# Handing half of the weight-residual split of a hybrid block from VectorE to GpSimd

### What is the reference?

```python
h = rmsnorm(x, g_mix)
proj = h @ w_in                                  # seven groups of 1024 columns, and 16 more
y_lru = (rg_lru(causal_depthwise_conv(lru_x, conv_w, conv_b), ...) * gelu(lru_gate))
y_fox = forgetting_attention(q, k, v, cum_logf)  # 16 heads of 64
merged = sigmoid(gate_lru) * (y_lru @ w_lru_out) + sigmoid(gate_fox) * (y_fox @ w_fox_out)
x = x + merged @ w_o
x = x + moe_ffn(rmsnorm(x, g_ffn), ...)          # 32 experts, w_gate_up and w_down from HBM
return rmsnorm(x, g_final)
```

### Which lines change?

Of each chunk VectorE subtracts only the front half (k-tiles 0 to 3) now; the back half (k-tiles 4 to 7) is subtracted by GpSimd, by an instruction of the same form. GpSimd does chunks 0 to 29 ahead of its one subtraction for the attention output (`hT_lo`), chunks 30 to 33 behind it, and chunks 34 to 39 behind its eight DMA issues for the experts' biases. TensorE waits for both halves at the start of a chunk; before, it waited for the back half only at k-tile 4. The loads into the ring still wait for both halves.

```diff
 @block.gpsimd
+            def split_upper(c):
+                g.wait_ge(hi_ready, c + 1)
+                src = mix[c % MIX_RING].rearrange("p (k n) -> p k n", k=KT)
+                g.tensor_tensor(w_lo[c % 2][:, KT // 2:, :], src[:, KT // 2:, :], w_hi[c % 2][:, KT // 2:, :].bitcast(F32),
+                                ALU.subtract).then_inc(lo_pool_ready, 1)
+
+            for c in range(30):
+                split_upper(c)
+
             g.wait_ge(o_hi_ready, 1)
             g.tensor_tensor(hT_lo[:, 0:6, :], Q[:, 0:6, :], hT_hi[:, 0:6, :].bitcast(F32), ALU.subtract).then_inc(o_lo_ready, 1)
+            for c in range(30, 34):
+                split_upper(c)
             g.wait_ge(o_psum, HEADS)
             for i in range(4):
                 g.dma_start(bgu_raw[...], b_gate_up...)
...
+            for c in range(34, MIX_CHUNKS):
+                split_upper(c)
 @block.vector
             def split_lower(c):
                 dve.wait_ge(hi_ready, c + 1)
                 src = mix[c % MIX_RING].rearrange("p (k n) -> p k n", k=KT)
-                for half, ready in ((slice(0, KT // 2), lo_front_ready), (slice(KT // 2, KT), lo_back_ready)):
-                    v.tensor_tensor(w_lo[c % 2][:, half, :], src[:, half, :], w_hi[c % 2][:, half, :].bitcast(F32),
-                                    ALU.subtract).then_inc(ready, 1)
+                v.tensor_tensor(w_lo[c % 2][:, 0:KT // 2, :], src[:, 0:KT // 2, :], w_hi[c % 2][:, 0:KT // 2, :].bitcast(F32),
+                                ALU.subtract).then_inc(lo_dve_ready, 1)
 @block.tensor, chunk(c)
                 pe.wait_ge(hi_ready, c + 1)
-                pe.wait_ge(lo_front_ready, c + 1)
+                pe.wait_ge(lo_dve_ready, c + 1)
+                pe.wait_ge(lo_pool_ready, c + 1)
                 free_pj(c)
                 for a in range(2):
                     for k in range(KT):
-                        if a == 0 and k == KT // 2:
-                            pe.wait_ge(lo_back_ready, c + 1)
```

More of the change, by code:

```diff
@@ L224, in hybrid_block @@
         chunk_done = sem("chunk_done")
-        hi_ready, lo_front_ready, lo_back_ready = sem("hi_ready"), sem("lo_front_ready"), sem("lo_back_ready")
+        hi_ready, lo_dve_ready, lo_pool_ready = sem("hi_ready"), sem("lo_dve_ready"), sem("lo_pool_ready")
         act_evac, dve_evac = sem("act_evac"), sem("dve_evac")
@@ L295, in mix_split @@
             def mix_split(c):
-                sp.wait_ge(lo_front_ready, c + 1)
-                sp.wait_ge(lo_back_ready, c + 1)
+                sp.wait_ge(lo_dve_ready, c + 1)
+                sp.wait_ge(lo_pool_ready, c + 1)
             free_after = {mix_at[i]: (lambda c=MIX_CHUNKS - MIX_RING + i + 1: mix_split(c)) for i in range(0, MIX_RING, 2)}
@@ L326, in _ @@
                 if c >= MIX_RING:
-                    sp.wait_ge(lo_front_ready, c - MIX_RING + 1)
-                    sp.wait_ge(lo_back_ready, c - MIX_RING + 1)
+                    sp.wait_ge(lo_dve_ready, c - MIX_RING + 1)
+                    sp.wait_ge(lo_pool_ready, c - MIX_RING + 1)
                 sp.dma_start(mix[c % MIX_RING].rearrange("p (k n) -> p k n", k=KT),
```

### What does the profiler show before the change?

The page is one execution under the profiler, slowest core; times in us unless marked ns, Lnnn a source line. Parts: engine busy times, 40 slices in busy tenths (PEclk is TensorE's granted clock), DMA queues, the critical chain, the costliest instruction groups (busy, mean ns, idle before and its releaser), DMA issues.

```text
span 1224.7 us, 14724 instructions
## 1 busy us (share of the span) xinstructions
PE 1158.7 (95%) x6454; PEld 604.2 (49%) x6454; DVE 344.8 (28%) x663; ACT 253.7 (21%) x411; POOL 22.7 (2%) x40
## 2 busy tenths in 40 slices
PE   4999999999999999999999999999999999999985
PEld 4999999999333343333334333333333333333321
DVE  4865987664110111101011210101010101010101
ACT  3456666535000010000001110000000000000002
POOL 3000000201000000000000000000000000000000
PEclk9999999999999999999999999999999999999999
DMA  9953444869999999999999999999999999999993
GB/s 250 292 173 121 155 139 148 268 228 413 378 428 427 429 428 428 427 427 427 427 427 429 427 428 427 429 428 427 428 428 426 428 428 428 427 427 429 428 427 155
DMA packets 73642, 449.84 MB, mean 367 GB/s; under 512 B 6876, under 2 KB 47912, under 8 KB 48872
## 3 DMA queue, kind: packets, MB, share of 16 engines
q1 hardware_dynamic: 72920, 447.03, 89.3%
q0 software_dynamic: 656, 1.84, 0.6%
HBM read 447.80 MB, written 1.05 MB: 367 GB/s over the span
## 4 chain that ended last, share of the span: by engine, by line
PE 63%; DMA 31%; DVE 2%; ACT 2%; issue 1%; SPq 0%; DVEq 0%; ACTq 0%
DMA slot<-in_w_gate_up 30%; PE pj L1202 21%; PE pj L1047 17%; PE gb L1226 12%; PE gb L1189 3%; PE pt L1233 2%; PE s L1233 2%; PE pj L1214 1%; PE ga L1189 1%; PE gb L1219 1%; PE pj L1195 1%; DMA mix<-in_w_in 1%; DVE w_lo L666 1%; ACT w_hi L448 1%; PE s L1089 1%
## 5 line engine op out<-in xcount | busy, mean ns | idle before, releaser
L1202 PE MATMUL pj<-slot,GL 128*64 128x512 f32 x2048 | 453.6, 595 | 30.8 <-DMA slot<-in_w_gate_up 30.6
L1202 PEld LDWEIGHTS pj<-slot,GL 128*64 128x64 f32 x2048 | 141.1, 137 | 326.8 <-issue 263.5
L934 DVE TENSOR_SCALAR x_sb<-pj 128x512 f32<-128x512 f32 x32 | 22.1, 691 | 730.4 <-PE pj L1202 730.4
L1226 PE MATMUL gb<-slot,x_sb 128*64 128x512 f32 x1024 | 226.8, 595 | 0.0
L1226 PEld LDWEIGHTS gb<-slot,x_sb 128*64 128x64 f32 x1024 | 70.7, 137 | 135.8 <-issue 135.8
L1047 PE MATMUL pj<-hT_hi,w_hi 128*128 128x256 f32 x448 | 128.8, 288 | 8.7 <-DVE hT_lo L671 7.6
L1047 PE MATMUL pj<-hT_hi,w_lo 128*128 128x256 f32 x448 | 127.2, 284 | 0.0
L572 ACT ACTIVATE x_sb<-x_sb 128x512 f32<-128x512 f32 x32 | 20.1, 630 | 512.8 <-DVE x_sb L934 512.8
L1047 PE MATMUL pj<-hT_lo,w_hi 128*128 128x256 f32 x448 | 125.3, 280 | 0.0
L666 DVE TENSOR_TENSOR w_lo<-mix,w_hi 128x1024 fp32r<-128x1024 f32 x80 | 96.1, 1242 | 49.3 <-ACT w_hi L448 45.1
L448 ACT ACTIVATE w_hi<-mix 128x2048 fp32r<-128x2048 f32 x40 | 76.4, 1911 | 88.4 <-PE pj L1047 82.3
(11 more groups left out here) (277 smaller groups left out, 957.2 us busy)
## 6 DMA issues: line engine op xcount, KB each, us to landing
slot<-in_w_gate_up SPq DMA_DIRECT2D x128, 2048.0 KB, 44.7
slot<-in_w_down SPq DMA_DIRECT2D x63, 2048.0 KB, 43.7
mix<-in_w_in SPq DMA_DIRECT2D x28, 1024.0 KB, 6.5
mix<-in_w_lru_out SPq DMA_DIRECT2D x4, 1024.0 KB, 5.0
mix<-in_w_fox_out SPq DMA_DIRECT2D x4, 1024.0 KB, 5.0
mix<-in_w_o SPq DMA_DIRECT2D x4, 1024.0 KB, 5.9
slot<-in_w_down SPq DMA_DIRECT2D x2, 1024.0 KB, 46.8
x_sb<-in_x SPq DMA_DIRECT2D x2, 512.0 KB, 4.5
```

The source lines that it names most:

```text
L934: v.tensor_scalar(gate, pj[0][:, :], LIMIT, None, ALU.min).then_inc(gate_ready, 1)
L1202: last = mm(pj[q // 2][h:h + SLOTS, :], hg[:, c, i, :], w[:, q * 512:(q + 1) * 512], start=False, stop=(c == GU_CHUNKS - 1))
L1226: last = mm(gb[h:h + SLOTS, :], actT[:, f % 4, f // 4, :], w[:, a * D + q * 512:a * D + (q + 1) * 512], start=False, stop=(f == KT - 1))
```

### How long did it take before?

| | |
|---|---|
| median of 3 runs | 1226.6 us (1225.73 to 1231.11) |
| profiled execution | 1226.6 us, span 1224.7 us |
| busy: TensorE matmul, VectorE, ScalarE, GpSimd | 1158.7, 344.8, 253.7, 22.7 us |
| `w_lo` subtractions on VectorE (80) | 96.1 us, mean 1242 ns |
| `w_hi` copies on ScalarE (40) | 76.4 us, mean 1911 ns |
| chain that ended last, share of the span | TensorE 63%, DMA 31% (the experts' weights 30%) |

### What happened to the run time?

Change in run time: +1.4%.

The changed kernel takes 1245.58 us (median of 4 runs, 1244.3 to 1246.22), against 1227.69 us (median of 4) for the kernel before: 17.9 us slower by these medians. Over all its runs the ratio is 1.0136, with a 95% interval of 1.0121 to 1.0149. The profiled execution took 1245.32 us, its span is 1243.5 us.

A forecast was written before the change was run, and what follows sets the result against it. The prediction took TensorE to bound the mixer stage, with the weight stream ending the run behind it. Its terms, +5, +4, +3 and +1 us, summed to +13 us, giving 1239 us, with a range of 1230 to 1250.

The forecast's parts named there:

- The two halves in a row: In each chunk's residual: GpSimd's and VectorE's subtractions will not overlap, so it is whole 2.40 + 1.22 = 3.62 us after w_hi.
- About 1.2 us of VectorE lost a chunk where it is full: Where VectorE is full, it loses about 2.40 - 1.22 = 1.2 us a chunk.
- Convolution to forget gate: Mixer stage from the convolution to the forget gate: estimated +5 us.
- Attention: Mixer stage's attention: estimated +4 us.
- The chunks behind it: Chunks behind the attention: estimated +3 us, as GpSimd's DMA issues delay chunk 34.
- The start: Start of the kernel, counted together with the last merges: estimated +1 us.
- A later mixer stage at nearly full price: End of the run: the weight stream's slots come free with the last mixer chunks, so mixer delay counts nearly fully.
- the sum of 13 us: Whole kernel: the estimates of +5, +4, +3 and +1 us added up to +13 us.

### Why was the prediction right, and where its sum was off?

**The main cause.** VectorE's and GpSimd's subtractions of a chunk do not run side by side, so the chunk's residual became longer, not shorter: 1.22 us on one and 2.39 us on the other stand in a row (3.44 us on the one that starts second), against 2 x 1.22 us on VectorE alone. GpSimd, besides, holds up others of VectorE's instructions on SBUF data, its convolution and its small scalings. With a GpSimd subtraction added to the kernel before, for which no compute engine waits, the kernel took 1251.85 us instead of 1226.46: the holding up alone is worth 25.4 us there, more than the change's 17.9. With GpSimd's half alone, and VectorE's left out, it took 1228.41 us, though its chunks started 3.5 us earlier and lost 3.8 us on the way: GpSimd being twice as slow does not explain the 17.9 us.

**The two halves in a row: right.** The forecast read it from a single instruction of the kernel before, which took 2853 ns instead of 1222 while GpSimd subtracted. One outlier in a min/median/max row, laid beside the other engine's timeline, told the sign of the change. It had the residual whole 3.62 us after `w_hi`; where both engines took up a chunk at once it was 3.5.

**About 1.2 us of VectorE lost a chunk where it is full: right in kind.** VectorE's busy time rose from 344.8 to 359.4 us although 40 subtractions left it, and its convolution steps went from 482 to 742 ns. In three chunks of the convolution six such steps took 4.75 to 4.86 us instead of 2.71: some 2.1 us lost against the 1.2 us that the offload spared, so 0.9 us a chunk.

**Convolution to forget gate, +5 us expected: 7.0 us measured** (from 1.7 us late at chunk 1 to 8.7 at chunk 10). The waits were sized too small: TensorE was 7.9 us late already when it started on chunk 6, 5.0 us of it from the wait for VectorE ahead of this one chunk (it was 2.9 us late at chunk 5). The sum had also left out TensorE's clock: after 4.7 us of standing ahead of chunk 6 the clock was at half speed, 1.2 GHz, for 4 us, and the chunk took 8.22 us instead of 5.93. Of these 2.3 us at most 1.1 reached the next chunk, as VectorE's half of that one was whole only at 77.37 us and TensorE started on it at 78.48.

**Attention, +4 us expected: 5.3 us measured** (8.7 to 14.0 us late, chunk 10 to chunk 28). All of it falls before chunk 18, and most in the 3.8 us between chunks 10 and 14. There the step failed in its size because it only reckoned with two-input instructions. The chain after the change has these two pieces on it (start, us, what):

```profile
113.92 2.50 DVE R L758
...
126.47 2.19 DVE stat L790
```

They are one-input instructions, the last scaling of the recurrence's gate and a step of 2 elements a partition, 0.35 and 0.17 us before. Each stood behind a subtraction of 2.3 to 3.4 us, and ScalarE and TensorE stood behind them. Here, too, the clock followed: it stood at 0.50 from 129.5 to 132.9 us, and the last six score matmuls ahead of chunk 14 took 1.87 us instead of 1.06. Chunk 14 itself took 6.45 us instead of 5.70, but chunk 15 was no later for it (12.4 us late, after 12.5). The other 1.6 us came at chunk 17, whose half VectorE began only 5.7 us after `w_hi`. With GpSimd only filling a buffer, where two-input instructions are not held up, such one-input steps, with what followed from them, made the kernel 7.7 us slower, 2.6 of that at one chunk by the clock.

**The chunks behind it, +3 us expected: 3.1 us measured** (14.0 to 17.1 us late, chunk 28 to chunk 39). Chunk 34 starts 7.0 us after chunk 33 (266.1 to 273.1 us) instead of 5.7, for GpSimd's DMA issues stand before its subtraction, as the forecast had said. With TensorE's wait for GpSimd's half put back to k-tile 4 it was 5.7 us again, and chunk 36 started 2.6 us earlier than in the changed kernel, this delay included: the wait that moved to the start of the chunk is most of this step. **The start, +1 us with the last merges: 1.7 us.** Here GpSimd won the first race, and VectorE's first residual took 3.37 us, where both halves had taken 2.36: chunk 0 started 1.1 us later. It also took 8.27 us instead of 7.61, as 22 of its matmuls, instead of 15, came at a pace of 0.21 us before it went to 0.12; the clock of the profile after stands at 0.50 from 17 to 27.1 us.

**A later mixer stage at nearly full price: right.** Chunk 39 starts 17.1 us later, and the span is 18.8 us longer. The 1.7 us that came on among the experts go with the clock near the end of the run: in the profile after the change it stood at 0.50 for 3.4 us (1221.8 to 1225.2 us), and before the change the same stretch of work ran at 1.00. With the wait put back to k-tile 4, where that stretch also ran at 1.00, only 0.2 us came on (14.6 us late at chunk 39, 14.8 at the end). Why the clock fell there in one profile and not in another stays open.

So at chunk 39 the sum of 13 us was 4.1 us short: 2.0 us in the convolution, 1.3 in the attention and 0.7 at the start. What it had undersized were the waits for VectorE, with the one-input instructions not counted at all; the clock, left out altogether, is worth at most 2.6 us of it (0.7 in chunk 0, 1.1 at chunk 6 and 0.8 ahead of chunk 14). The range to 1250 us held the result of 1245.58.

### What carries over to other kernels?

Before handing part of an elementwise job to GpSimd, look in the trace for an instruction of VectorE that ran beside one of GpSimd and compare it with its median: if it was stretched to GpSimd's end, the two take turns, and the offload costs GpSimd's duration less what it took off VectorE, in every stretch where VectorE is full. Rising busy time of an engine that was given less to do is the sign afterwards. Price a stall of TensorE with what its clock gives up behind it (one chunk of 5.93 us took 8.22, another 8.55), less what a later wait would have cost anyway, and mind the tiny instructions on the chain: a step of 2 elements a partition stood for 2.19 us, and a subtraction of 1024 for 2.2.

### What did the runs show of the hardware that I had not expected?

- A `tensor_scalar` of 128x2 elements took 0.17 us before and up to 2.32 us beside a GpSimd subtraction; one of 128x256 went from 0.35 to 2.49 us. Either stood until the subtraction had ended, whatever its size.
- GpSimd fills, which read nothing, left the two-input subtraction at 1243 ns (1242 without) and stretched the one-input scaling of 128x128 from 287 to 840 ns. Reductions of 128x128 kept their 286 ns in every run, beside GpSimd's subtractions too.
- Which of two instructions released by the same event goes first is a matter of 25 to 50 ns, and it decides which engine loses time: 1.0 us of GpSimd (3.44 instead of 2.39) or 2.2 us of VectorE (3.45 instead of 1.23).
